# Gate weights asked for earlier, v and u placed otherwise in two units, and the last out projection in two contraction halves

## The chip, the cores and the metric

The kernel runs on one Trainium2 chip, on all 8 cores, each with its own share of the batch: 4 prompt sequences of 2048 positions and 2 sample streams of 32. The metric is the device time of the slowest core in microseconds (us), the median of several runs.

## The reference

Two layers of one mixer, each followed by a LayerNorm. In each layer:

```python
h = jnp.einsum('bsd,de->bse', x, w_in)
u, v, ga, bv, bg, gb = jnp.split(h, ...)              # 512 columns each
u = jax.nn.gelu(u); v = layer_norm(jax.nn.gelu(v), a_ln_g, a_ln_b)
y_a = u * spatial_gating(v, a_ws, a_bias) * jax.nn.silu(ga)
a = bv * jax.nn.sigmoid(bg)
c, new_hist = depthwise_causal_conv(conv_hist, a, b_conv_w, b_conv_b)   # width 31
y_b = jax.nn.silu(layer_norm(c, b_ln_g, b_ln_b)) * jax.nn.silu(gb)
y = jnp.einsum('bse,ed->bsd', jnp.concatenate([y_a, y_b], axis=-1), w_out)
x_new = layer_norm(ALPHA * x + y, post_ln_g, post_ln_b)
```

Outputs are x after both layers for prompt and sample rows, the last 30 rows of a, and the sample's v.

## The kernel before

The work is cut into 32 units of 512 positions, 16 of layer 0 and 16 of layer 1 (`LU` = 16, `NU` = 32). The "seam" is the passage from unit 15 to unit 16, where all weights change. The sample rows ride along in units 0 to 3 and 16 to 19: names with s or z are theirs.

Each engine has its own program, written out by hand, that loops over the units; semaphores tie them together. In unit n TensorE does the blocks bg, bv and gb (four groups of 8 matmuls of 128x512 each), then the out projection of unit n - 1 in two parts with a part of the depthwise convolution of unit n behind each, then v, the statistics matmuls of the convolution's LayerNorm, u, ga, and the spatial gating (SGU). Unit 0 has no out projection and its convolution stands behind u. The out projection of unit 31 ends the program (`pe_out`, L522 to L535).

PSUM is a ring of eight banks. The order in which keys are added to the ring (L133 to L170) gives each group its bank; a group waits (`pe_free`, L369) until the engine that reads the group eight places ahead of it has cleared it: ScalarE (A) or VectorE (D).

ScalarE reads the blocks with tanh, Silu or Gelu, reads the convolution (L667, L668), scales v into vn (`act_vn`, L736), squares the residual rows (`act_out`, L613) and applies Silu to the normalised convolution (`act_cs`, L594). DVE makes a2T from bv (L903), sums the convolution (`dve_csum`, L932 to L941), makes rstd (`dve_rstd`, L974 and L955 to L967), normalises (`dve_cnorm`, L1026, L1028), makes the SGU product (`dve_sgu`, L1043), yB (`dve_yb`, L831), adds the residual (L859) and does the two steps of the norm (`dve_norm`, L845, L848). POOL makes the moments of a row block (L1140 to L1150), the rstd of v (`pool_vrstd`, L1179, L1181), u times ga (L1195) and yA (L1206).

The queues: POOL's (q0) loads all weights (`pool_weight`, L1112), xT in layer 0 and writes x1b. SP's (q1) does the shuffle for the convolution (`sp_shuffle`, L1338: eight transfers, then two copies that shift the rows, L1342), the same for the sample rows (L1349, L1353), residual loads and stores (L1403, L1394), the unshuffle that brings the convolution into yB's order (`sp_unshuffle`, L1362), the transposed xT of layer 1 (L1320) and the convolution history (L1442, L1444). Each queue is in order, and SP waits in it. `act_gb` (L645) writes sgb, which yB of the unit before reads, so it waits for that yB.

In the prologue POOL asks for bg, bv, gb, v, u and WmT. Then, in unit 0, it waits for the copies of both shuffles before it asks for ga, xT of unit 1, o0 and o1:

```python
                if n == 0:
                    for h in range(2):
                        e.wait_ge(s_sb[h], 16)
                    e.wait_ge(z_sb, 16)
                    pool_weight(e, 0, "ga")
```

## Time and profile before

| | us |
|---|---|
| median of 3 runs | 2107.76 |
| lowest, highest | 2107.74, 2108.62 |
| profiled execution | 2110.5 |
| its span on the slowest core (core 5) | 2108.7 |
| spans of the eight cores | 2093.3 to 2108.7 |
| PE, DVE, ACT, POOL busy | 94%, 63%, 51%, 40% |
| mean granted clock of TensorE, per core | 0.981 to 0.985 |

The times in a trace count from the start of that core's span. An idle time in brackets is that of the engine just ahead of the row, with what ended it. A row of a queue (SPq, or a DMA of POOL) is the issue, not the transfer.

### The profile page before, as it was taken

The numbers are of one execution on the slowest core, as the hardware profiler recorded it, in microseconds if no ns is written. First come the engines' busy times: TensorE is split into PE (matmuls) and PEld (weight loads), VectorE is DVE, ScalarE is ACT, GpSimd is POOL, SyncE is SP. The second block draws the span as 40 slices with busy tenths as digits, with TensorE's granted clock in tenths as the row PEclk, the third lists the DMA queues.
The fourth block names the chain that finished last, engine by engine and source line by source line (L and its number), as shares of the span: only waits on it lengthen the run. The fifth ranks groups of instructions, "written<-read, shape, count | busy, mean of one in ns | idle before, by whom it ended". The sixth has DMA issues, their size and how long they took to land.

```text
span 2108.7 us, 51894 instructions; the slowest of 8 cores (2093.3 to 2108.7 us)
## 1 busy us (share of the span) xinstructions
PE 1991.6 (94%) x18466; PEld 966.8 (46%) x18466; DVE 1322.0 (63%) x2359; ACT 1077.1 (51%) x2235; POOL 841.9 (40%) x1262
## 2 busy tenths in 40 slices
PE   5699999999999999999979999999999999999994
PEld 2344444444444444444434444444444444444441
DVE  2266676666667666666644776666766666676665
ACT  1355555455555555545534564545555454555542
POOL 1143354344345434434533433433442443344244
PEclk9899999999999999999989999999999999999997
DMA  9854554544554454457678334334333333433322
GB/s 149 155 149 136 142 145 147 142 119 133 146 152 136 147 138 133 134 142 172 160 157 184 122 118 117 115 122 132 127 122 118 125 109 122 133 129 126 111 107 77
DMA packets 159901, 282.01 MB, mean 134 GB/s; under 512 B 88160, under 2 KB 92128, under 8 KB 155808
## 3 DMA queue, kind: packets, MB, share of 16 engines
q1 hardware_dynamic: 143088, 227.56, 33.5%
q0 software_dynamic: 16560, 51.16, 14.6%
q8 instruction: 150, 2.46, 0.5%
q14 instruction: 103, 0.84, 0.1%
HBM read 140.40 MB, written 85.54 MB: 107 GB/s over the span
## 4 chain that ended last, share of the span: by engine, by line
PE 84%; DMA 6%; DVE 3%; issue 2%; ACT 2%; SPq 1%; POOL 0%; DVEq 0%; POOLq 0%; ACTq 0%
PE pb L386 46%; PE pb L533 21%; PE pb L411 9%; PE pb L438 6%; DMA ncp<-alast 2%; DMA Sb<-a2T 1%; DMA w_gb<-wb 1%; ACT tmpa L745 1%; DMA w_ga<-wb 1%; SPq L1362 1%; DVE yT L831 1%; PE pb L471 1%; DMA za<-cch 1%; PE pb L503 1%; DMA csq<-cT 0%
## 5 line engine op out<-in xcount | busy, mean ns | idle before, releaser
L533 PE MATMUL pb<-w_o,yT 128*128 128x512 bf16 x2048 | 459.7, 383 | 31.3 <-DVE yT L831 30.9
L859 DVE SCALAR_TENSOR_TENSOR xres<-xres,pb 128x512 f32<-128x512 f32 x256 | 173.1, 686 | 289.5 <-PE pb L533 289.1
L533 PEld LDWEIGHTS pb<-w_o,yT 128*128 128x128 bf16 x2048 | 199.3, 99 | 278.3 <-issue 49.3
L613 ACT ACTIVATE nt_a<-xres 128x512 bf16<-128x512 f32 x256 | 162.0, 633 | 273.8 <-DVE xres L859 273.7
L1140 POOL TENSOR_TENSOR psc<-pst 128x2 f32<-128x2 f32 x128 | 60.7, 474 | 592.9 <-ACT nt_a L613 583.8
L1195 POOL TENSOR_TENSOR tT<-tT,tmpa 128x512 f32<-128x512 f32 x128 | 169.5, 1353 | 268.0 <-ACT tmpa L745 268.0
L386 PE MATMUL pb<-xT,w_bg 128*128 128x512 bf16 x1024 | 228.0, 381 | 35.0 <-DMA w_bg<-wb 19.3
L386 PE MATMUL pb<-xT,w_ga 128*128 128x512 bf16 x1024 | 229.0, 382 | 18.9 <-DMA w_ga<-wb 18.9
L386 PE MATMUL pb<-xT,w_bv 128*128 128x512 bf16 x1024 | 229.0, 382 | 6.3 <-DVE tmpa L1043 4.0
L386 PE MATMUL pb<-xT,w_u 128*128 128x512 bf16 x1024 | 226.4, 379 | 0.5 <-issue 0.5
L411 PE MATMUL pb<-w_v,xT 128*128 128x512 bf16 x1024 | 226.6, 379 | 0.0
L386 PE MATMUL pb<-xT,w_gb 128*128 128x512 bf16 x1024 | 226.3, 379 | 0.0
L645 ACT ACTIVATE sgb<-pb 128x512 f32<-128x512 f32 x128 | 76.0, 597 | 281.5 <-PE pb L386 236.5
L903 DVE SCALAR_TENSOR_TENSOR a2T<-tmpa,pb 128x512 bf16<-128x512 f32 x128 | 88.5, 691 | 208.6 <-PE pb L386 206.5
L845 DVE SCALAR_TENSOR_TENSOR xres<-xres,psc,pg 128x1024 f32<-128x1024 f32 x128 | 164.1, 1282 | 31.4 <-POOL prs L1150 29.4
L848 DVE SCALAR_TENSOR_TENSOR xres<-xres,prs,pbb 128x1024 f32<-128x1024 f32 x128 | 164.4, 1285 | 14.4
L386 PEld LDWEIGHTS pb<-xT,w_bg 128*128 128x128 bf16 x1024 | 98.2, 98 | 154.0 <-issue 41.5
L386 PEld LDWEIGHTS pb<-xT,w_ga 128*128 128x128 bf16 x1024 | 100.6, 99 | 141.2 <-issue 22.8
L1206 POOL TENSOR_TENSOR yT<-tmpa,tT 128x512 bf16<-128x512 f32 x128 | 159.3, 1277 | 11.4 <-DVE tmpa L1043 11.4
L386 PEld LDWEIGHTS pb<-xT,w_bv 128*128 128x128 bf16 x1024 | 100.7, 98 | 129.0 <-issue 10.4
L386 PEld LDWEIGHTS pb<-xT,w_gb 128*128 128x128 bf16 x1024 | 99.8, 98 | 120.4 <-issue 0.8
L386 PEld LDWEIGHTS pb<-xT,w_u 128*128 128x128 bf16 x1024 | 99.9, 98 | 114.9 <-issue 0.9
(161 smaller groups left out, 2683.3 us busy)
## 6 DMA issues: line engine op xcount, KB each, us to landing
xres<-xp SPq DMA_DIRECT2D x64, 512.0 KB, 8.3
csq<-cT SPq DMA_DIRECT2D x128, 256.0 KB, 2.4
x1f<-xres SPq DMA_DIRECT2D x64, 512.0 KB, 2.7
xres<-x1f SPq DMA_DIRECT2D x64, 512.0 KB, 6.2
...
Sb<-a2T SPq DMA_DIRECT2D x256, 68.0 KB, 2.1
...
```

The lines of the kernel that those rows point to most:

```text
L386: ins = e.matmul(bank(key)[:, :], lhsT=W[kind][:, k, 128 * m:128 * m + 128], rhs=x[:, k, :], start=(k == 0), stop=(k == 7))
L411: ins = e.matmul(bank(key)[:, :], lhsT=x[:, k, 128 * j:128 * j + 128], rhs=W["v"][:, k, :], start=(k == 0), stop=(k == 7))
L438: ins = e.matmul(bank((n, "conv", 2 * R + q // 2))[32 * j:32 * j + 32, c0:c0 + TH], lhsT=Wst[rows, g, i, :], rhs=Sb[rows, g, 2 * i:2 * i + ...
L533: ins = e.matmul(bank(key)[:, :], lhsT=yT[:, k, 128 * j:128 * j + 128], rhs=W["o0" if n2 == 0 else "o1"][:, k, :], start=(k == 0), stop=(k ...
L613: e.activation(out=junk[:, n2, :], in_=xres[j][:, 512 * n2:512 * n2 + 512], func=AF.Square, accum_out=pst[:, j, 1, n2:n2 + 1]).then_inc(s_ ...
L645: e.activation(out=b_gb(m), in_=bank(key)[:, :], func=AF.Silu).then_inc(s_ev["A"], 1)
L845: e.scalar_tensor_tensor(out=xr[:], in0=xr[:], scalar=psc[:, j, 0:1], in1=pg[:], op0=ALU.subtract, op1=ALU.mult).then_inc(s_wb, 1)
L848: e.scalar_tensor_tensor(out=xr[:], in0=xr[:], scalar=prs[:, j:j + 1], in1=pbb[:], op0=ALU.mult, op1=ALU.add).then_inc(s_xo, 1)
L859: e.scalar_tensor_tensor(out=xres[j][:, 512 * n2:512 * n2 + 512], in0=xres[j][:, 512 * n2:512 * n2 + 512], scalar=ALPHA, in1=bank(key)[:, ...
L903: ins = e.scalar_tensor_tensor(out=a2seg[:, m::4, 15:15 + TT // 2], in0=by_phase(b_tanh(m)), scalar=1.0, in1=by_phase(bank(key)[:, :]), op ...
L1195: e.tensor_tensor(out=b_u(m), in0=b_u(m), in1=b_ga(m), op=ALU.mult).then_inc(s_um, 1)
L1206: e.tensor_tensor(out=yT[:, m, :], in0=b_sgu(m), in1=b_u(m), op=ALU.mult).then_inc(s_ya, 1)
```

## The change

POOL asks for ga of layer 0 right behind u, ahead of WmT, and in unit 0 no longer waits for the sample rows' copy. In units 16 and 31 (`early_v`) v stands ahead of the out projection of the unit before, with its Gelu, statistics and vn, and u stands behind the convolution, ahead of the statistics matmuls. In unit 31 DVE does the SGU products between convolution channels 1 and 2 of its normalisation, and the last norm of unit 30 behind it; SP stores and loads that row block at the end. The out projection of unit 31 runs the first half of the contraction (yA) for all eight banks, then the second (yB).

```diff
+    early_v = {LU, NU - 1}
...
         ring_block(n, "gb", "A")
+        if n in early_v:
+            ring_block(n, "v", "A")
...
-        ring_block(n, "v", "A")
-        if n:
+        if n in early_v:
+            ring_block(n, "u", "A")
             ring_stats(n)
...
+        def pe_out_last(e, un):
+            n = un.n
+            keys = [(n, "out", i) for i in range(8)]
+            for key in keys:
+                pe_free(e, key)
+            for k in range(4):
+                e.wait_ge(s_ya, 4 * n + k + 1)
+                for i, key in enumerate(keys):
+                    e.matmul(bank(key)[:, :], lhsT=yT[:, k, 128 * (i // 2):128 * (i // 2) + 128],
+                             rhs=W["o0" if i % 2 == 0 else "o1"][:, k, :], start=(k == 0), stop=False)
+            e.wait_ge(s_yb, 4 * n + 4)
+            for i, key in enumerate(keys):
+                for k in range(4, 8):
+                    ins = e.matmul(bank(key)[:, :], lhsT=yT[:, k, 128 * (i // 2):128 * (i // 2) + 128],
+                                   rhs=W["o0" if i % 2 == 0 else "o1"][:, k, :], start=False, stop=(k == 7))
+                ins.then_inc(s_grp, 1)
...
+            if n in early_v:
+                act_v(e, un)
+                act_vn(e, un)
...
-            dve_norm(e, un, 3)
+            if n < NU - 2 or n == NU - 1:
+                dve_norm(e, un, 3)
...
-            if n:
+            if n in early_v:
+                dve_vbn(e, un)
+                dve_vshift(e, un)
+                dve_out(e, units[n - 1], un)
+                dve_rstd(e, un)
+            elif n:
...
-            dve_cnorm(e, un)
-            dve_sgu(e, un)
+            if n == NU - 1:
+                dve_cnorm(e, un, range(2))
+                dve_sgu(e, un)
+                dve_cnorm(e, un, range(2, 4))
+                dve_norm(e, units[n - 1], 3)
+            else:
+                dve_cnorm(e, un)
+                dve_sgu(e, un)
...
             pool_weight(e, 0, "u")
+            pool_weight(e, 0, "ga")
...
-                    e.wait_ge(z_sb, 16)
-                    pool_weight(e, 0, "ga")
...
+                if n in early_v:
+                    pool_vrstd(e, un)
                 if n:
                     pool_out(e, units[n - 1])
...
+            sp_store(e, units[-2], range(3, 4))
+            sp_xload(e, units[-1], range(3, 4))
             sp_store(e, units[-1])
```

POOL in the prologue and unit 0, before (WmT is the SGU matrix, sm the rstd of v, w_o both halves of the out weights):

```order
L1112 DMA w_gb<-wb 128x4096
L1112 DMA w_v<-wb 128x4096
L1112 DMA w_u<-wb 128x4096
L1241 DMA WmT<-a_wsT 128x1024 x2
L1112 DMA w_ga<-wb 128x4096
L1117 DMA xT<-xpT 128x4096
L1112 DMA w_o<-wb 128x4096 x2
```

and changed:

```order
L1161 DMA w_gb<-wb 128x4096
L1161 DMA w_v<-wb 128x4096
L1161 DMA w_u<-wb 128x4096
L1161 DMA w_ga<-wb 128x4096
L1291 DMA WmT<-a_wsT 128x1024 x2
L1166 DMA xT<-xpT 128x4096
L1161 DMA w_o<-wb 128x4096 x2
```

ga's request has moved ahead of WmT's; POOL's wait now stands between WmT and xT.

PE in unit 16, from gb to ga, before (xa is the sample's x, csq the sums of the convolution):

```order
L386 MATMUL pb<-xT,w_gb 128x512 x32
L399 MATMUL pb<-xa,w_gb 128x64 x32
L533 MATMUL pb<-w_o,yT 128x512 x32
L438 MATMUL pb<-Sb,Wst 32x256 x128
L533 MATMUL pb<-w_o,yT 128x512 x32
L438 MATMUL pb<-Sb,Wst 32x256 x128
L411 MATMUL pb<-w_v,xT 128x512 x32
L471 MATMUL pb<-csq,onesb 128x256 x4
L386 MATMUL pb<-xT,w_u 128x512 x32
L399 MATMUL pb<-xa,w_u 128x64 x32
L386 MATMUL pb<-xT,w_ga 128x512 x32
```

and changed:

```order
L393 MATMUL pb<-xT,w_gb 128x512 x32
L406 MATMUL pb<-xa,w_gb 128x64 x32
L418 MATMUL pb<-w_v,xT 128x512 x32
L540 MATMUL pb<-w_o,yT 128x512 x32
L445 MATMUL pb<-Sb,Wst 32x256 x128
L540 MATMUL pb<-w_o,yT 128x512 x32
L445 MATMUL pb<-Sb,Wst 32x256 x128
L393 MATMUL pb<-xT,w_u 128x512 x32
L406 MATMUL pb<-xa,w_u 128x64 x32
L478 MATMUL pb<-csq,onesb 128x256 x4
L393 MATMUL pb<-xT,w_ga 128x512 x32
```

v's 32 matmuls have moved ahead of the out projection of unit 15, and the statistics behind u.

DVE in unit 31, from the normalisation to yB, before:

```order
L1026 TENSOR_TENSOR cT<-cT,mean_sb 128x512
L1028 TENSOR_TENSOR cT<-cT,rstd_b 128x512
L1026 TENSOR_TENSOR cT<-cT,mean_sb 128x512
L1028 TENSOR_TENSOR cT<-cT,rstd_b 128x512
L1026 TENSOR_TENSOR cT<-cT,mean_sb 128x512
L1028 TENSOR_TENSOR cT<-cT,rstd_b 128x512
L1026 TENSOR_TENSOR cT<-cT,mean_sb 128x512
L1028 TENSOR_TENSOR cT<-cT,rstd_b 128x512
L1043 SCALAR_TENSOR_TENSOR tmpa<-pb,cvec,Bt 128x512 x4
L831 TENSOR_TENSOR yT<-csq,sgb 128x2x256 x4
```

and changed:

```order
L1064 TENSOR_TENSOR cT<-cT,mean_sb 128x512
L1066 TENSOR_TENSOR cT<-cT,rstd_b 128x512
L1064 TENSOR_TENSOR cT<-cT,mean_sb 128x512
L1066 TENSOR_TENSOR cT<-cT,rstd_b 128x512
L1081 SCALAR_TENSOR_TENSOR tmpa<-pb,cvec,Bt 128x512 x4
L1064 TENSOR_TENSOR cT<-cT,mean_sb 128x512
L1066 TENSOR_TENSOR cT<-cT,rstd_b 128x512
L1064 TENSOR_TENSOR cT<-cT,mean_sb 128x512
L1066 TENSOR_TENSOR cT<-cT,rstd_b 128x512
L882 SCALAR_TENSOR_TENSOR xres<-xres,psc,pg 128x1024
L885 SCALAR_TENSOR_TENSOR xres<-xres,prs,pbb 128x1024
L868 TENSOR_TENSOR yT<-csq,sgb 128x2x256 x4
```

The SGU products stand in the middle of the normalisation now, and the last norm of unit 30 has come in behind it, ahead of yB.

## Rows read from the trace of the kernel before

**Rows 1.** Waits of PE, core 5: us in total, times, longest.

```profile
PE pb L533 <- DVE yT L831: 30.9, 5, 13.4
PE pb L386 <- DMA w_ga<-wb: 18.9, 1, 18.9
```

**Rows 2.** Timeline, 0 to 135 us, core 5: start us, us, engine, line, operation.

```profile
57.96 1.35 SPq L1342 DMA_DIRECT2D Sb<-Sb  x2
...
61.73 2.68 PE L438 MATMUL pb<-Sb,Wst 64*32 64x256 bf16 x169
...
68.91 0.53 POOL L1112 DMA_DIRECT2D w_ga<-wb  x1 [50.09 <-DMA xa<-xa]
...
74.12 2.93 ACT L736 ACTIVATE vn<-tmpa,sm 128x512 bf16<-128x512 f32 x4 [11.84 <-DVE sm L1010]
...
83.65 0.69 DVE L941 TENSOR_TENSOR csq<-csq 128x512 bf16<-128x512 f32 x1
...
85.46 9.83 PE L386 MATMUL pb<-xT,w_ga 128*128 128x512 bf16 x32 [18.94 <-DMA w_ga<-wb]
...
96.72 0.61 PE L471 MATMUL pb<-csq,onesb 128*128 128x256 bf16 x4
...
98.28 7.08 PE L386 MATMUL pb<-xT,w_bg 128*128 128x512 bf16 x32
```

**Rows 3.** DMA issues, 0 to 130 us: tiles, queue, count, KB each, median us to landing.

```profile
w_v<-wb POOLq DMA_DIRECT2D x1, 1024.0 KB, 28.8
w_u<-wb POOLq DMA_DIRECT2D x1, 1024.0 KB, 35.3
```

**Rows 4.** DMA queues, 44 to 48 us: packets, MB, share of 16 engines.

```profile
q0 software_dynamic: 66, 0.41, 65.5%
q1 hardware_dynamic: 70, 0.14, 22.4%
```

**Rows 5.** Timeline of core 5, SP and PE, 79 to 128 us.

```profile
79.33 17.30 SPq L1403 DMA_DIRECT2D xres<-xp  x4
...
96.72 6.08 SPq L1442 DMA_DIRECT2D ncs<-alast  x2
...
107.07 3.88 SPq L1362 DMA_DIRECT2D csq<-cT  x4
...
127.91 7.07 PE L533 MATMUL pb<-w_o,yT 128*128 128x512 bf16 x32
```

**Rows 6.** Timeline of core 5 at the seam, PE and DVE.

```profile
1064.20 1.10 PE L399 MATMUL pb<-xa,w_gb 128*128 128x64 bf16 x32
...
1073.97 2.57 DVE L831 TENSOR_TENSOR yT<-csq,sgb 128x512 bf16<-128x512 f32 x4
...
1076.79 9.11 PE L533 MATMUL pb<-w_o,yT 128*128 128x512 bf16 x32 [11.50 <-DVE yT L831]
...
1147.58 9.55 PE L533 MATMUL pb<-w_o,yT 128*128 128x512 bf16 x32 [4.00 <-DVE yT L831]
```

**Rows 7.** Timeline of core 5 at the seam, POOL and SP.

```profile
1108.21 1.15 POOL L1112 DMA_DIRECT2D w_o<-wb  x2
...
1123.06 14.92 SPq L1362 DMA_DIRECT2D csq<-cT  x4
```

**Rows 8.** Timeline of core 5 in unit 31, DVE, SP and PE.

```profile
2053.09 0.42 DVE L974 SCALAR_TENSOR_TENSOR nt_a<-pb,nt_a 128x256 f32<-128x256 f32 x1
...
2066.38 3.04 SPq L1362 DMA_DIRECT2D csq<-cT  x4
...
2071.33 4.20 DVE L831 TENSOR_TENSOR yT<-csq,sgb 128x512 bf16<-128x512 f32 x4 [2.12 <-DMA csq<-cT]
...
2075.78 16.56 PE L533 MATMUL pb<-w_o,yT 128*128 128x512 bf16 x64 [13.42 <-DVE yT L831]
```

**Rows 9.** Line 1362 (the unshuffle of unit 15), 1030 to 1080 us.

```profile
L1362 SPq DMA_DIRECT2D csq<-cT x4: 485/543/1290, 1045.0 to 1047.5; - x4
DMA to landing us min/median/max: 26.0/26.2/26.4
```

More of the change, by code:

```diff
@@ L147, in build_nc @@
                     pb.add((n, "conv", CONV_ORDER[m]), "A")
-        ring_block(n, "v", "A")
-        if n:
+        if n in early_v:
+            ring_block(n, "u", "A")
             ring_stats(n)
-        ring_s_conv(n, 0)
-        ring_block(n, "u", "A")
-        ring_s_conv(n, 1)
+        else:
+            ring_block(n, "v", "A")
+            if n:
+                ring_stats(n)
+            ring_s_conv(n, 0)
+            ring_block(n, "u", "A")
+            ring_s_conv(n, 1)
         if n == 0:
@@ L561, in pe_program @@
                 pe_in_block(e, un, "gb")
+                if n in early_v:
+                    pe_v(e, un)
                 if n:
@@ L565, in pe_program @@
                         pe_conv(e, un, (part,))
-                pe_v(e, un)
-                if n:
+                if n in early_v:
+                    pe_in_block(e, un, "u")
                     pe_stats(e, un)
-                if n in after1:
-                    pe_s_conv(e, after1[n], 0)
-                pe_in_block(e, un, "u")
-                if n in after1:
-                    pe_s_conv(e, after1[n], 1)
+                else:
+                    pe_v(e, un)
+                    if n:
+                        pe_stats(e, un)
+                    if n in after1:
+                        pe_s_conv(e, after1[n], 0)
+                    pe_in_block(e, un, "u")
+                    if n in after1:
+                        pe_s_conv(e, after1[n], 1)
                 if n == 0:
@@ L584, in pe_program @@
                     pe_s_out(e, after2[n])
-            pe_out(e, units[-1], range(4))
+            pe_out_last(e, units[-1])
         def act_cs(e, un):
@@ L768, in act_unit @@
                     act_conv(e, un, (part,))
-            act_v(e, un)
-            if n:
+            if n in early_v:
+                act_u(e, un)
                 act_mean(e, un)
-            if n in after1:
-                act_s_conv(e, after1[n], 0)
-            act_u(e, un)
-            act_vn(e, un)
-            if n in after1:
-                act_s_conv(e, after1[n], 1)
+            else:
+                act_v(e, un)
+                if n:
+                    act_mean(e, un)
+                if n in after1:
+                    act_s_conv(e, after1[n], 0)
+                act_u(e, un)
+                act_vn(e, un)
+                if n in after1:
+                    act_s_conv(e, after1[n], 1)
             if n == 0:
@@ L1017, in dve_s_vshift, with dve_cnorm @@
                                    op0=ALU.mult, op1=ALU.mult).then_inc(z_vsh, 1)
-        def dve_cnorm(e, un):
+        def dve_cnorm(e, un, rs=range(4)):
             n, TH = un.n, TT // 2
@@ L1023, in dve_cnorm @@
             rstd = rstd_b[:, 0:TH].unsqueeze(1).broadcast_to([128, 2, TH])
-            for r in range(4):
+            for r in rs:
                 c = halves(cb(r))
@@ L1091, in dve_unit @@
                 dve_rstd(e, un)
-            dve_cnorm(e, un)
-            dve_sgu(e, un)
+            if n == NU - 1:
[3 more added lines that the diff above has]
+                dve_norm(e, units[n - 1], 3)
+            else:
+                dve_cnorm(e, un)
+                dve_sgu(e, un)
             if n in after1:
@@ L1279, in pool_program @@
                     pool_weight(e, 1, "o1")
-                pool_vrstd(e, un)
+                if n not in early_v:
+                    pool_vrstd(e, un)
                 if n == LU - 1:
@@ L1387, in sp_s_store, with sp_store @@
             e.dma_start(out=ys if l else x1f[ROWS:ROWS + NS, :], in_=xres_s).then_inc(z_xst, 16)
-        def sp_store(e, un):
+        def sp_store(e, un, js=range(4)):
             n = un.n
-            for j in range(4):
+            for j in js:
                 r = un.row0 + 128 * j
@@ L1394, in sp_store, with sp_xload @@
                 e.dma_start(out=(yp if un.layer else x1f)[r:r + 128, :], in_=xres[j][:]).then_inc(s_xst[j], 16)
-        def sp_xload(e, un):
+        def sp_xload(e, un, js=range(4)):
             n = un.n
-            for j in range(4):
+            for j in js:
                 r = un.row0 + 128 * j
@@ L1423, in sp_program @@
                     sp_s_xload(e, after2[n])
+                soon = range(3 if n == NU - 1 else 4)
                 if n:
-                    sp_store(e, units[n - 1])
+                    sp_store(e, units[n - 1], soon)
                 if n in after3:
@@ L1436, in sp_program @@
                     sp_params(e, 1)
-                sp_xload(e, un)
+                sp_xload(e, un, soon)
                 if un.last or n in host:
```

3 lines of the change are left out of this document (2 added, 1 removed).

## The prediction

> **What bounds the kernel now.** I read the page's head first (the engines' shares and the span), then the waits of TensorE, then the timeline around each long wait. The slowest core spans 2108.7 us, and TensorE waits in only a few places: 30.9 us in five waits ahead of an out projection, for DVE's yT, and once 18.9 us for ga's weights [rows 1]. Everything else is a steady loop of matmuls that the change leaves alone. So the change is worth what it gets out of three stretches: unit 0, the seam (units 15 to 17) and the end. Sums are made against the profiled execution (2110.5 us, span 2108.7); the median of the runs shown, 2107.76, is 2.7 lower, and I carry the difference over to it.
>
> **Unit 0: ga's weights asked for early.** Now conv starts at 61.73 and is done at 66.5; ga starts at 85.46 after 18.94 idle, and its 32 matmuls take 9.83 instead of the 7.07 of a later block [rows 2, 5], which is a low clock for the first ones. ga's request leaves POOL at 68.91, since POOL waited for the sample rows' shuffle. After the change it leaves at about 17.8. The loads land one after the other: v 28.8 after its issue, u 35.3 after its own, half a microsecond later, so one block costs 35.3 + 0.5 - 28.8 = 7.0 us of the DMA engines [rows 3], and ga lands at about 17.2 + 35.3 + 7.0 = 59.5 to 61. It is there before conv is.
>
> It isn't free. SP's queue moves the conv shuffle at the same time, and its last part lands at 57.96, when the copy that shifts the rows is issued [rows 2]. Between 44 and 48 us the load queue (q0) moves 66 packets and SP's (q1) 70, while q0 takes 65.5% of the engines' time and q1 22.4% [rows 4]: packet for packet, and a weight packet is the larger one. q1 still has more packets to go than q0, so all of ga's 7.0 us goes ahead of the shuffle's end: 57.96 + 7.0 = 65.0. The bounds are 0 (q1 isn't held up) and 7.6. With the copy (issued 58.0 and 58.7, conv started at 61.73, its landing hidden by u's matmuls; I take 2.6 from issue to landing as for a shuffle without load, so 60.6) conv then starts at 67.6 instead of 61.73, after 5.9 us idle. The Trainium skill, "DMA: Bandwidth & Descriptors", section "Issuing engines are not separate DMA queues", says that DMAs of any engine run on the same 16 DMA engines and interleave; by that rule, too, the early request slows the shuffle, and the trace agrees (65.5% + 22.4% of the engines busy in those four microseconds).
>
> POOL now waits for the prompt rows' copies alone and is released at 58.7 + 7.0 + 2.6 = 68.3 instead of 68.91. From its release to vn it is 74.12 - 68.91 = 5.2, less 0.5 for ga's issue that has gone: vn at 73.0, 1.1 earlier than now. vn, the conv evacuations and the sums end 84.34 - 74.12 = 10.2 later [rows 2]: 83.2. ga runs on TensorE from about 73 to 83, and ScalarE gets to its first evacuation (a table load and one activation, 1.9) at 83.7. The statistics start at 84.2 instead of 96.72, unit 1 at 85.9 instead of 98.28 [rows 2]. **Term: -12.4**; ends -16.5 (shuffle not held up: statistics at 80.2) and -8 (copy and conv slowed too, 4 more).
>
> Behind it, in unit 1, out(0) starts at 127.91 and needs the unshuffled yB. SP issues residual loads for 17.30 us, then the sample history for 6.08, then the unshuffle at 107.07 [rows 5], landing about 7 after its last issue: 117.7. TensorE will want yB at 127.91 - 12.4 - 2.6 = 112.9. ga's 7.0 us has left that backlog, so SP is free at 102.8 - 7.1 = 95.7 and the unshuffle lands at 106.3: hidden, with 6.6 to spare. If the backlog doesn't shrink at all, it lands at 113.4 plus what the sample shuffle loses, since POOL's next loads no longer wait for it; that is the third rival.
>
> **Seam: v(16) ahead of out(15).** Now TensorE finishes gb(16) with its sample part at 1065.2 and idles 11.50 until out(15) at 1076.79; yB comes at 1073.97 to 1076.5 [rows 6]. Put there, v's four blocks take 6.9 (a block's 7.07 overlaps the next by some 0.15). But the ring of eight banks gives v2 the bank of the sample bv, which DVE clears just ahead of yB (1073.87), and v3 that of gb0, which ScalarE clears after yB. So two blocks (3.5) fill the gap, the clock falls after 5 us idle as it does now, and out(15) starts at about 1077.6. TensorE arrives at out(16) 6.9 - 0.8 = 6.1 earlier, less what the clock takes: about 5.5, that is 1138.1 instead of 1147.58 - 4.00.
>
> It then waits. out(16) already waits 4.00 for yB [rows 6], and yB for the unshuffle, whose issue takes SP 14.92 us because q1 crawls under o0's and o1's loads, asked for at 1108.21 [rows 7]. Those loads, and SP's residual loads and sample history, all stand behind the last norm of out(15). That norm comes later: ScalarE now does vn(16), 2.93 as in unit 0 [rows 2], between the last v and the first square of out(15), and POOL's moments and DVE's norms wait for the squares. Part of it is caught up before norm 3; I take 2.0 later (bounds 0 and 2.93 with as much for DVE's statistics of v, 4). So yB(16) and out(16) come 2.0 later than now. **Term: +2.0**; ends -5.5 (out(16) not held) and +4.
>
> **End: v(31) ahead of out(30), norms moved, out(31) in halves.** v(31) and out(30) only change places (6.9 each). The statistics follow u now, not v, and u ends at 2053.7, where TensorE ends it on its way to ga and SGU, which aren't moved. DVE has neither norm 3 nor the v statistics ahead of rstd any more, so it starts rstd as soon as ScalarE has the mean, at 2055.4 instead of 2053.09 [rows 8]. rstd is 4.4, two cnorm are four operations of 0.69 [rows 2]: they end at 2062.7. The four SGU products (3.0) end at 2065.7, cnorm 2 and 3 at 2068.5. Their Silu and the second pair's issue follow: landing at 2069.7 + 1.2 + 2.4 = 2072.8. Now the four issues start at 2066.38 and yB starts at 2071.33, with 4.20 for four products while POOL writes yA [rows 8]. After the change yA is done at about 2069 and yB needs 2.6: 2075.4, against 2075.53. So yB isn't earlier. The gain is in the halves: k 0 to 3 of all eight banks run before yB (from 2065.8, when the last SGU bank is cleared, 6.9 or 9 at a low clock), and behind yB each bank has four matmuls left, not eight. The first two banks are full 3.4 us earlier if the clock is low as in the 16.56 us of now, and 5.8 earlier if the first half has warmed it. From there POOL's moments and DVE's norms set the pace, as they do now. **Term: -4.8**; ends -1 (yB late by a further 3.8) and -7.
>
> **Sum:** -12.4 + 2.0 - 4.8 = -15.2, so 2110.5 becomes 2095.3 and the median 2107.76 becomes **2092.5**.
>
> **The rivals.**
> (1) The seam pays in full: out(16) isn't held, because the unshuffle is issued earlier on cores with less traffic. For it: ScalarE reaches the Silu of cnorm 5 us earlier. Against: the issue is stuck in q1's traffic, not in the Silu [rows 7]. -12.4 - 5.5 - 4.8: 2085.1.
> (2) The shuffle of unit 0 isn't held up, q1 being a queue of its own. For it: q1's share rises over the stretch. Against [rows 4]. -16.5 + 2.0 - 4.8: 2088.5.
> (3) The backlog takes back two thirds of unit 0: POOL's xT(1), o0 and o1 now run beside the sample shuffle, on whose landing SP waits before it issues pg, the residual loads and the unshuffle. With 8 us of loss out(0) starts at 123.7: -4.2 + 2.0 - 4.8 = -7.0: 2100.8.
> (4) The end gains nothing (yB 4.8 late, DVE's SGU products being ahead of cnorm 2 and 3): -10.4: 2097.4.
> (5) Slower: at the seam the last unshuffle part of unit 16, issued now at 1137.4, falls behind a full load queue, as that of unit 15 did (issued 1047.5, landed 26.4 later, at 1073.9 [rows 9]). It would be issued at 1139.4, land at 1165.8, and out(16) start at 1168.6, 21 later than now: -12.4 + 21 - 4.8 = +3.8, with a clock dip +4.3: 2112.1. It decides for slower from a landing 17 us later than now. Against: after o1 nothing is asked for on q0 there.
>
> **How the numbers follow.** Forecast 0.42, (1) 0.17, (2) 0.13, (3) 0.15, (4) 0.09, (5) 0.04. A measurement of this kernel tells about 0.2% (4.2 us) from no change. All cases but (5) are faster; the forecast's own range from its ends is 2087 to 2098. The range of 2083 to 2101 takes in (1), (2), (4) and most of (3). Faster by over 0.2%: 0.89; within it, the far end of (3): 0.07; slower: 0.04.
>
> **What the profile after would show.** Right: no wait for ga; a wait of 4 to 7 us ahead of conv(0); unit 1 starting at 84 to 88; two v blocks in the seam's gap, then a wait ahead of out(16) of 8 to 12 us; the last 32 matmuls behind yB alone. Wrong, if conv(0) still starts at 62, if out(0) in unit 1 waits for yB, if out(16) waits less than 4, or if yB(31) comes more than 2 us earlier or later relative to the end of SGU(31).

## The result, and the profile after

Over 20 runs of each, the median is 2105.89 us where the kernel before has 2110.89, and the ratio is **0.9984**, with a 95% interval of 0.9976 to 0.9991. The medians are over all runs, while this ratio and every ratio below leave out the runs in which the cores of one die showed a lower clock. The kernel is 0.16% faster: the interval excludes 1, but the size is inside the 0.2% that I had called no change. I had forecast 15.2 us less (0.9928), and 2105.89 is beyond the upper end of my range, 2101. In the profiled executions the slowest core spans 2103.4 us after and 2108.7 before, and the mean of the eight spans is 2098.6 and 2103.6.

Unit 0 of core 5 first: the timeline of TensorE's engine, which answers to [rows 2, 5].

```profile
65.60 6.51 PE L445 MATMUL pb<-Sb,Wst 64*32 64x256 bf16 x256 [7.75 <-DMA Sb<-Sb]
72.05 7.08 PE L393 MATMUL pb<-xT,w_ga 128*128 128x512 bf16 x32
...
84.35 8.58 PE L393 MATMUL pb<-xT,w_bg 128*128 128x512 bf16 x32
97.87 9.18 PE L393 MATMUL pb<-xT,w_bv 128*128 128x512 bf16 x32 [4.93 <-DVE tmpa L1081]
...
115.74 7.07 PE L540 MATMUL pb<-w_o,yT 128*128 128x512 bf16 x32
```

ga waits for nothing, the convolution starts at 65.60 instead of 61.73, and unit 1 starts at 84.35 instead of 98.28. On this core out(0) doesn't wait. The seam on the same core, the same view:

```profile
1050.88 1.10 PE L406 MATMUL pb<-xa,w_gb 128*128 128x64 bf16 x32
1051.81 3.62 PE L418 MATMUL pb<-w_v,xT 128*128 128x512 bf16 x16
1055.89 3.61 PE L418 MATMUL pb<-w_v,xT 128*128 128x512 bf16 x16 [0.46 <-DVE alast L960]
1059.34 7.07 PE L540 MATMUL pb<-w_o,yT 128*128 128x512 bf16 x32
...
1089.44 1.19 PE L478 MATMUL pb<-csq,onesb 128*128 128x256 bf16 x4 [4.32 <-DVE csq L978]
...
1134.21 9.82 PE L540 MATMUL pb<-w_o,yT 128*128 128x512 bf16 x32 [9.51 <-DVE yT L868]
```

out(15) starts 8.5 us behind the sample's gb, where it was 12.6 [rows 6], and out(16) starts 83.3 behind it, where it was 83.4. What v had filled is waited for later: 4.32 ahead of the statistics matmuls, which had no such wait before, and 9.51 ahead of out(16), where it was 4.00. In unit 31, DVE's timeline from rstd to yB:

```profile
2050.57 0.43 DVE L1001 TENSOR_TENSOR csq<-rstd_b 128x256 f32<-128x256 f32 x1
2051.10 1.30 DVE L1003 TENSOR_TENSOR csq<-csq 128x256 f32<-128x256 f32 x1
2052.51 1.30 DVE L1005 SCALAR_TENSOR_TENSOR rstd_b<-csq,rstd_b 128x256 f32<-128x256 f32 x1
2053.91 1.57 DVE L1064 TENSOR_TENSOR cT<-cT,mean_sb 128x512 f32<-128x512 f32 x1
2055.59 1.56 DVE L1066 TENSOR_TENSOR cT<-cT,rstd_b 128x512 f32<-128x512 f32 x1
2057.08 0.68 DVE L1064 TENSOR_TENSOR cT<-cT,mean_sb 128x512 f32<-128x512 f32 x1
...
2058.47 2.72 DVE L1081 SCALAR_TENSOR_TENSOR tmpa<-pb,cvec,Bt 128x512 f32<-128x512 f32 x4
2061.11 1.35 DVE L1064 TENSOR_TENSOR cT<-cT,mean_sb 128x512 f32<-128x512 f32 x1
2062.57 1.57 DVE L1066 TENSOR_TENSOR cT<-cT,rstd_b 128x512 f32<-128x512 f32 x1
2064.06 1.75 DVE L1064 TENSOR_TENSOR cT<-cT,mean_sb 128x512 f32<-128x512 f32 x1
...
2070.90 2.59 DVE L868 TENSOR_TENSOR yT<-csq,sgb 128x512 bf16<-128x512 f32 x4 [1.71 <-DMA csq<-cT]
```

and POOL's, in the same stretch (its products of u and ga, then yA):

```profile
2050.63 5.98 POOL L1244 TENSOR_TENSOR tT<-tT,tmpa 128x512 f32<-128x512 f32 x4 [4.66 <-ACT tmpa L775]
2059.42 5.84 POOL L1255 TENSOR_TENSOR yT<-tmpa,tT 128x512 bf16<-128x512 f32 x4 [2.81 <-DVE tmpa L1081]
```

Laid over each other, the two show it: DVE's operations take 1.3 to 1.75 us while POOL multiplies and 0.43 to 0.69 when it doesn't; the SGU products alone, one of whose inputs stands in PSUM, keep their 0.7 each beside yA. In the kernel before, POOL started those products only when DVE was at the last operation of its normalisation (SGU(31) is L503, core 5; the L1028 row is from DVE's timeline):

```profile
2057.94 2.93 ACT L736 ACTIVATE vn<-tmpa,sm 128x512 bf16<-128x512 f32 x4 [2.81 <-DVE sm L1010]
2061.27 1.08 PE L503 MATMUL pb<-WmT,vn 128*64 128x128 bf16 x32
2062.87 0.69 DVE L1028 TENSOR_TENSOR cT<-cT,rstd_b 128x512 f32<-128x512 f32 x1
2063.03 5.32 POOL L1195 TENSOR_TENSOR tT<-tT,tmpa 128x512 f32<-128x512 f32 x4 [8.23 <-ACT tmpa L745]
```

TensorE in unit 31 after the change, from the statistics on:

```profile
2045.71 0.38 PE L478 MATMUL pb<-csq,onesb 128*128 128x256 bf16 x2 [1.16 <-DVE csq L978]
...
2053.62 1.08 PE L510 MATMUL pb<-WmT,vn 128*64 128x128 bf16 x32
2061.45 8.73 PE L552 MATMUL pb<-w_o,yT 128*128 128x512 bf16 x32 [6.74 <-DVE tmpa L1081]
2073.64 7.07 PE L557 MATMUL pb<-w_o,yT 128*128 128x512 bf16 x32 [3.47 <-DVE yT L868]
```

The last 32 matmuls stand behind yB alone, as they should, but yB ends 19.9 us behind the start of SGU(31), where it was 14.3 before, in the mean of the cores.

**Where the time went, by stage.** I read the start of six operations, and the end of DVE's last one, from the timeline of each core, and take means over the eight cores (the second column has behind the slash the standard deviation between the cores, called spread below). "bv(1)" is that block of unit 1. "Seam" is from the sample's gb in unit 16 to the sample's out in unit 18; "middle" from there to SGU(31); "end" from SGU(31) to DVE's last operation.

| | unit 1 starts | bv(1) to out(0) | seam | middle | end | span, mean | slowest |
|---|---|---|---|---|---|---|---|
| before | 97.1 | 18.2 / 0.5 | 192.6 | 801.6 | 41.4 | 2103.6 | 2108.7 |
| after | 83.8 | 18.2 / 1.7 | 195.8 | 803.6 | 43.1 | 2098.6 | 2103.4 |

At the start of the seam's stretch the changed kernel is 11.9 us ahead, the seam takes 3.2 back, and what follows 3.7: 2.0 in the middle and 1.7 at the end. One profiled execution stands behind each row of such a table.

### The profile page after: what moved, and what is told of

Same layout as the page of the kernel before. It is cut to its first block, busy times and chain, and to the rows that moved or that the text cites. A ratio compares the mean times of both kernels' runs of the same rounds, so it can differ in the third digit from the quotient of the medians.

```text
span 2103.4 us, 51897 instructions; the slowest of 8 cores (2090.1 to 2103.4 us)
## 1 busy us (share of the span) xinstructions
PE 1996.3 (95%) x18466; PEld 968.7 (46%) x18466; DVE 1333.2 (63%) x2359; ACT 1075.8 (51%) x2235; POOL 844.7 (40%) x1262
## 4 chain that ended last, share of the span: by engine, by line
PE 81%; DMA 6%; DVE 5%; issue 3%; ACT 2%; SPq 1%; POOL 1%; DVEq 0%; POOLq 0%; ACTq 0%
PE pb L393 45%; PE pb L540 20%; PE pb L418 9%; PE pb L445 5%; DMA Sb<-a2T 2%; DMA ncp<-alast 2%; DMA w_gb<-wb 1%; ACT tmpa L775 1%; PE pb L510 1%; SPq L1413 1%; ACT vn L766 1%; DVE yT L868 1%; PE pb L478 1%; DMA za<-cch 1%; DVE csq L1003 1%
## 5 line engine op out<-in xcount | busy, mean ns | idle before, releaser
L540 PE MATMUL pb<-w_o,yT 128*128 128x512 bf16 x1984 | 441.3, 381 | 8.6 <-DVE yT L868 8.3
L540 PEld LDWEIGHTS pb<-w_o,yT 128*128 128x128 bf16 x1984 | 192.0, 98 | 245.1 <-issue 20.5
L418 PEld LDWEIGHTS pb<-w_v,xT 128*128 128x128 bf16 x1024 | 97.7, 98 | 122.4 <-issue 9.2
```

The source lines that it names most:

```text
L418: ins = e.matmul(bank(key)[:, :], lhsT=x[:, k, 128 * j:128 * j + 128], rhs=W["v"][:, k, :], start=(k == 0), stop=(k == 7))
L540: ins = e.matmul(bank(key)[:, :], lhsT=yT[:, k, 128 * j:128 * j + 128], rhs=W["o0" if n2 == 0 else "o1"][:, k, :], start=(k == 0), stop=(k ...
```

## The experiments

All edits are against the kernel before or the changed one, as said. The stages of all runs stand in one table behind the last; ratios are to the kernel before, run beside it on the same chip, with 95% intervals.

**One part at a time.** a_ga has the two edits of POOL alone, b_seam `early_v = {LU}`, c_endplace `early_v = {NU - 1}` with DVE's and SP's edits of unit 31, d_halves this line alone:

```diff
-            pe_out(e, units[-1], range(4))
+            pe_out_last(e, units[-1])
```

> The kernel before with the change of unit 0 alone: ga asked for behind u, no wait for the sample rows' copy; seam, unit 31 and the last out projection as before. Theory (the two traces, stage by stage): unit 0 gained 11.9 us at the start of the seam in the mean of eight cores and all of it is kept to the end: 12 us faster, a ratio of 0.9943 (0.993 to 0.9955); the seam's stretch (sample gb of unit 16 to the sample's out) and the end last as long as before within 1.5 us. Rival (an earlier unit 0 is given back later, in other transfers or in the core's own spread): at most 6 us faster, 0.997 or above, with the seam's stretch over 4 us longer.

> The kernel before with the change of the seam alone: v and its statistics ahead of the out projection in unit 16 only. Theory: the stretch from the sample gb of unit 16 to the sample's out is 3 us longer in the mean of the cores (0 to 8 on single ones), with a wait of 8 to 10 us ahead of out(16) where it was 4: ratio 1.0015 (1.000 to 1.003). Rival (the loss belongs to unit 0's shift, which brought other traffic to the seam): the stretch is 3 to 6 us shorter, ratio 0.998.

> The kernel before with the new placement of unit 31 alone (v ahead of out(30), u behind the convolution, SGU products between channels 1 and 2 of the normalisation, norm 3 of unit 30 behind it); the out projection of unit 31 whole, as before. Theory (placement costs what the halves gain and more, since POOL's four products u times ga now run beside DVE's rstd and normalisation and slow them): from the start of SGU(31) to DVE's end some 47 us where it is 41.7, DVE's operations of the normalisation at 1.3 to 1.75 us beside POOL's products, where they are 0.69; 8 us slower in all, ratio 1.004 (1.0025 to 1.005). Rival (the placement is neutral, as I forecast, and the halves gain nothing): within 1.5 us of before, 0.9993 to 1.0007.

> The kernel before with the last change alone: the out projection of unit 31 in two contraction halves. Theory: yB comes as before (14.3 us behind the start of SGU(31)), the second half is 32 matmuls in 7.1 us, TensorE ends 9 us sooner, DVE some 5 us sooner, since POOL's moments and DVE's norms then set the pace: ratio 0.9977 (0.997 to 0.9985). Rival (the halves gain nothing, because every row block is full only near the end of the second half): within 1.5 us of before.

Measured: a_ga 0.9990 (0.9965 to 1.0015), b_seam 1.0028 (1.0016 to 1.0039), c_endplace 1.0040 (1.0020 to 1.0060), d_halves 0.9994 (0.9983 to 1.0006). In stages: unit 1 starts 12.5 earlier in a_ga, but the spread between cores from bv(1) to out(0) is 3.3 us, on two cores the stretch is 25.4 instead of 18, and the slowest core gains 4.9 where the mean gains 8.9. Neither its theory (0.9943) nor its rival came: the seam isn't longer, as the rival had it. One of the eight runs behind its ratio, 2130.53, lifts it; the other seven lie between 2103.81 and 2113.05. b_seam's seam is 3.6 longer, and its theory held. c_endplace loses 2.6 in the middle and 5.1 at the end: its theory held, with this on core 5 (the tile cT on DVE in unit 31, nanoseconds as min/median/max):

```profile
L1064 DVE TENSOR_TENSOR cT<-cT,mean_sb x4: 1570/1660/1751, 2050.0 to 2061.4; 128x512 f32<-128x512 f32 x4
```

where the kernel before has

```profile
L1026 DVE TENSOR_TENSOR cT<-cT,mean_sb x4: 683/684/693, 2057.9 to 2062.1; 128x512 f32<-128x512 f32 x4
```

d_halves gained 1.4 at the end, not 5: its ratio is that of its rival, for another reason. Its timeline of TensorE and DVE says why:

```profile
2062.43 8.94 PE L552 MATMUL pb<-w_o,yT 128*128 128x512 bf16 x32 [7.38 <-POOL yT L1248]
...
2064.05 4.21 DVE L868 TENSOR_TENSOR yT<-csq,sgb 128x512 bf16<-128x512 f32 x4 [2.13 <-DMA csq<-cT]
...
2071.21 7.07 PE L557 MATMUL pb<-w_o,yT 128*128 128x512 bf16 x32
```

The first half can't start before yA, after 7.4 us idle, and takes 8.94 for 32 matmuls where the second half takes 7.07. The stretches of the same core show the granted clock, in the third column from the right, behind the busy time of each engine:

```profile
2062.40:2065.00 2.60, 2.57 (x7) 0.95 (x8) 0.95 (x1) 0.00 (x0) 2.60 (x3) 0.50 0.39 158
2065.00:2068.00 3.00, 3.00 (x13) 1.23 (x12) 3.00 (x4) 0.00 (x0) 1.41 (x1) 0.79 0.00 0
2068.00:2071.00 3.00, 3.00 (x16) 1.35 (x15) 0.26 (x1) 0.00 (x0) 0.00 (x0) 1.00 0.02 5
```

That is 0.50 in the first 2.6 us, the lower level of 1.2 GHz, a stretch with both levels, and 1.00, the upper level of 2.4 GHz. The half ends at 2071.2, 3 us after yB.

**The end: is it POOL beside DVE?** g_whole undoes the split of the normalisation in the changed kernel; h_hold also keeps POOL off it:

```diff
         def pool_um(e, un):
             n = un.n
+            if n == NU - 1:
+                e.wait_ge(s_cn, 8 * n + 8)
...
-                dve_cnorm(e, un, range(2))
-                dve_sgu(e, un)
-                dve_cnorm(e, un, range(2, 4))
+                dve_cnorm(e, un)
+                dve_sgu(e, un)
```

> The changed kernel with DVE's normalisation of unit 31 in one piece ahead of the SGU products again; v, norm 3 and the halves as in the change. Theory (POOL's products beside DVE are what makes the normalisation slow, not only the order): rstd and the first normalisation operations still take 1.3 to 1.6 us, yB ends 18 us behind the start of SGU(31), where the changed kernel has 19.9 and before 14.3; DVE's end is within 1 us of the changed kernel's 43.1. Rival (the split order alone is to blame): the normalisation's operations are 0.69 and 0.42 and yB ends 15 us or less behind SGU(31).

> As g_whole, and POOL's four products u times ga of unit 31 wait until DVE has done the normalisation, so that they can't run beside it. Theory: every rstd and normalisation operation is back at 0.42 and 0.69 us, the normalisation is done 4 us sooner than in g_whole, yB ends 14.5 us behind SGU(31)'s start (13.5 to 16); the second half of the out projection still starts at +18 to +19.5, because the first half at a low clock (8.9 us) starts only with yA, and DVE ends at 41 to 43. Rival (DVE's operations are slow for another reason: the buffers, or the matmuls beside them): they stay over 1.2 us with POOL idle.

Measured, with one profiled execution of each and no ratio: in g_whole yB ends 18.0 behind the start of SGU(31), and operations of rstd and normalisation still take 1.30 and 1.57 where POOL's products run beside them:

```profile
2044.59 0.42 DVE L1001 TENSOR_TENSOR csq<-rstd_b 128x256 f32<-128x256 f32 x1
2045.12 1.30 DVE L1003 TENSOR_TENSOR csq<-csq 128x256 f32<-128x256 f32 x1
...
2047.93 1.57 DVE L1064 TENSOR_TENSOR cT<-cT,mean_sb 128x512 f32<-128x512 f32 x1
```

In h_hold they don't (the groups of DVE by line in unit 31, busy and mean ns):

```profile
L868 DVE TENSOR_TENSOR yT<-csq,sgb 128x512 bf16<-128x512 f32 x4 | 4.8, 1271 | 0.0
L1081 DVE SCALAR_TENSOR_TENSOR tmpa<-pb,cvec,Bt 128x512 f32<-128x512 f32 x4 | 3.0, 751 | 3.0 <-POOL tT L1245 3.0
L1066 DVE TENSOR_TENSOR cT<-cT,rstd_b 128x512 f32<-128x512 f32 x4 | 2.8, 692 | 0.4
...
L885 DVE SCALAR_TENSOR_TENSOR xres<-xres,prs,pbb 128x1024 f32<-128x1024 f32 x1 | 2.1, 2101 | 0.1
...
L1005 DVE SCALAR_TENSOR_TENSOR rstd_b<-csq,rstd_b 128x256 f32<-128x256 f32 x2 | 0.9, 426 | 0.2
```

That DVE's operations are slow beside POOL's products is shown: with POOL waiting, every operation of the normalisation is back at 0.69 and of rstd at 0.42. But yB ended at +18.5, not at +14.5: it and norm 3 of unit 30 (its second step takes 2.10 where it takes 1.28 alone) now run beside yA, so the contention has only moved. The end is 41.7 and 42.0, where the changed kernel has 43.1. What norm 3 costs by standing ahead of yB wasn't tried by itself. Two rows of other kernels agree: yB took 4.20 beside yA before [rows 8] and 2.59 alone after. The Trainium skill, "SBUF — State Buffer", section "Who interferes with whom", says that a DVE instruction with two SBUF inputs contends with a GpSimd instruction that reads SBUF, and that one with at most one such input doesn't, outside the modes that use two ports. The trace agrees: 0.69 becomes 1.57 for two inputs in SBUF, and the four SGU products of the changed kernel (L1081), with one input in PSUM and one in SBUF, take 743 to 745 ns each, though only the first ends before POOL's yA begins.

**The tail behind yB.** j_tail is ga early and halves, and DVE adds all residuals of unit 31 before the first norm:

```diff
-                if j:
+                if j and n < NU - 1:
                     dve_norm(e, un, j - 1)
...
-            dve_norm(e, un, 3)
+            for j in range(0 if n == NU - 1 else 3, 4):
+                dve_norm(e, un, j)
```

> e_ga_halves, with DVE adding all four residual row blocks of unit 31 before the first norm. Theory (behind yB it is the chain of POOL's moments and DVE's norms, 4.7 us for each row block, that sets the end; POOL's small operations take 0.2 us and 1.3 beside a norm): the moments of the first blocks are done while DVE still adds residuals, and from SGU(31)'s start to DVE's end it is 37.3 us (36.8 to 38.2) where e_ga_halves has 39.7: a ratio 0.001 lower. Rival (the first norm's delay is carried to the end): 39.7 or more.

Measured: 0.9959 (0.9939 to 0.9980), and an end of 39.0, only 0.7 less than the 39.7 of the kernel that it is built on. The moments of two blocks were done before the first norm, as hoped, but those of the last two ran beside norms, and there POOL's operations take 1.05 to 1.62 instead of 0.2 to 0.6, so that each later norm waits 1.59 for them. I had priced them too low.

**The seam.** n_vn_late is b_seam with vn moved:

```diff
                 act_v(e, un)
-                act_vn(e, un)
...
+                act_vn(e, un)
                 act_u(e, un)
                 act_mean(e, un)
```

> b_seam, with ScalarE scaling v into vn behind out(15)'s squares and not ahead of them. Theory (vn stands between v and the first square, and everything that out(16) waits for stands behind the norms of out(15)): from yB(15) to the last norm's end the stretch is 35.2 us in b_seam on cores 3 and 5, 30.7 to 32 in before, and 31 to 32 here; the seam's stretch from the sample gb to the sample's out loses the 3.6 us that b_seam had put on (192.6 before, 196.2 in b_seam), 190 to 193.5. Rival (the norms aren't what delays out(16), but the loads' traffic): the norms come 4 us earlier and the seam's stretch stays over 195.

Measured: 1.0021 (1.0007 to 1.0034). From the start of yB(15) to that of the last norm's second step it is 33.1 us on cores 3 and 5, where b_seam has 35.2 and before 30.7 to 31.1. So vn costs 2.1 of the 4.2; DVE's statistics of v, which have also moved ahead of the residuals, are what is left there, argued and not tried. The seam is 193.8. Since kernels with one and the same seam give 189.9 to 195.7 here (14 profiles, mean 192.1), and those with the changed one 195.3 to 198.9 (5 profiles, mean 196.7), the cost of the seam's change is about 4.6 us, and one profile of n_vn_late can't say how much of it went.

**What follows unit 0.** f_ga_wait is a_ga with POOL's wait for the sample copy kept, ahead of xT, o0 and o1. i_xt_first has halves too, and the wait between xT and o0. In p_o_behind the wait, o0 and o1 stand behind POOL's rstd of v:

```diff
                     for h in range(2):
                         e.wait_ge(s_sb[h], 16)
...
-                if n == 0:
-                    pool_weight(e, 0, "o0")
-                    pool_weight(e, 0, "o1")
...
                     pool_vrstd(e, un)
+                if n == 0:
+                    e.wait_ge(z_sb, 16)
+                    pool_weight(e, 0, "o0")
+                    pool_weight(e, 0, "o1")
```

> ga asked for early as in a_ga, but POOL still waits for the sample rows' copy before it asks for xT of unit 1, o0 and o1. Theory (out(0) is late on some cores of a_ga because those 3 MB run beside the sample shuffle, on which SP waits before all that is behind it): the sample copy is issued 7 to 9 us behind the shuffle's first part and not 18 to 20, the stretch from bv(1) to out(0) is 18.2 us on every core, with a spread under 1, where a_ga had 20.8 and 3.3; the mean of the spans is 2 to 3 us below a_ga's, unless bg(1) waits up to 3 us for xT. Rival (out(0)'s lateness has another cause, such as the weights ahead): the stretch stays at 20 or above with a spread over 2.

> e_ga_halves, with POOL waiting for the sample rows' copy between xT of unit 1 and o0: xT is asked for at once, o0 and o1 once the sample shuffle is through. Theory (f_ga_wait lost its 9 us only by xT's lateness, and it is o0's and o1's 2 MB that hold the sample shuffle up): unit 1 starts at 83 to 85, the sample copy is issued 11 to 14 us behind the copy of the prompt rows, not 18 to 20, and the stretch from bv(1) to out(0) is 18.2 us with a spread under 1; 1 to 2 us less than e_ga_halves in the mean of the spans, a ratio to before of 0.993 to 0.996. Rival (o0 and o1 come too late, or the residual loads then stand beside them): out(0) waits 3 us or more on half of the cores, ratio 0.997.

> e_ga_halves, with o0 and o1 asked for behind POOL's rstd of v in unit 0, and there behind the sample rows' copy. Theory (i_xt_first and f_ga_wait lost their 9 to 13 us because POOL's rstd of v, and with it vn and all that ScalarE evacuates, stood behind the wait for the sample copy; the wait itself helps): vn of unit 0 starts at 72 to 74, unit 1 at 83 to 85, as in e_ga_halves, and the stretch from bv(1) to out(0) is 17 to 18.5 us with a spread under 1, where the kernels with o0 and o1 asked at once have 18.2 to 21.6 with 1.4 to 3.3; mean of the spans 2 us below those, ratio 0.994 (0.9925 to 0.996). Rival (the spread of out(0) isn't o0's and o1's doing; f_ga_wait and i_xt_first merely came late enough to hide it): out(0) still waits 3 us or more on at least two cores, ratio as e_ga_halves or j_tail, 0.9946 to 0.996.

Measured: f_ga_wait 0.9992 (0.9969 to 1.0014), i_xt_first 1.0010 (0.9998 to 1.0022), p_o_behind 1.0016 (0.9994 to 1.0038). In the first two out(0) doesn't wait (18.0 and 17.5, spreads 0.9 and 0.5), but unit 1 starts at 93.0 and 97.7: not for xT, as I had it, since TensorE's two longest waits in i_xt_first are these (core 5, 60 to 130 us):

```profile
PE pb L406 <- ACT csq L698: 9.8, 1, 9.8
PE pb L445 <- DMA Sb<-Sb: 4.7, 1, 4.7
```

ScalarE reads the convolution only behind vn, and vn stood behind the wait, through POOL's rstd of v: it starts at 82.97 on core 5, and at 72.82 in e_ga_halves. So the line of the change that takes the wait for `z_sb` away is worth 8.4 us of unit 1's start beside an early ga (93.0 in f_ga_wait, 84.6 in a_ga). And p_o_behind shows that the coverage of out(0) in those two came from the later unit 1: with unit 1 at 82.8, out(0) waits on seven of eight cores. SP's rows of core 5 show where the time went, in p_o_behind

```profile
84.28 15.50 SPq L1448 DMA_DIRECT2D xres<-xp  x4
...
101.99 13.01 SPq L1407 DMA_DIRECT2D csq<-cT  x4
```

and in the changed kernel:

```profile
91.22 2.28 SPq L1454 DMA_DIRECT2D xres<-xp  x4
...
98.12 4.09 SPq L1413 DMA_DIRECT2D csq<-cT  x4
```

o0 and o1, asked for at 79.47 and landing 19.1 us later, now run beside the residual loads, which take 15.50 us to issue, and the last part of the unshuffle leaves at about 115 and not at 102. From issue to landing a part of the unshuffle takes 11.1 us, hardly more than the 10.7 of the changed kernel (6.8 before). My theory fell: of the three places tried for o0 and o1, asking at once is the best.

r_rstd_first puts the rstd of v first instead (o0 and o1 as in the change):

```diff
                 if n == 0:
+                    pool_vrstd(e, un)
                     for h in range(2):
                         e.wait_ge(s_sb[h], 16)
...
-                if n not in early_v:
+                if n and n not in early_v:
                     pool_vrstd(e, un)
```

> e_ga_halves, with POOL's rstd of v in unit 0 ahead of its wait for the prompt rows' copies. Theory (in unit 0 that rstd stands in POOL behind the copy, though DVE's statistics of v are done at 55; vn waits for it to 72.8, and behind vn stand all of ScalarE's convolution reads): vn starts at 62 to 63, unit 1 at 80.5 to 82.5 where e_ga_halves has 83.3, since TensorE's ga, which starts behind conv at 72 to 73, then sets the end; the rest is as in e_ga_halves, out(0) waiting on some cores: ratio 0.9935 to 0.9965. Rival (what unit 0 gains is lost again in out(0)'s wait for the unshuffle, which doesn't come earlier): unit 1 starts sooner, but out(0) at 116 or later in the mean, as in e_ga_halves.

Measured: 0.9984 (0.9968 to 1.0000). vn starts at 60.4 and unit 1 at 81.0, 2.3 earlier than without; bv(1) starts 4.2 earlier (92.5, where it was 96.7). But out(0) starts at 118.9: on every core it waits (26.4, spread 0.4), on core 5 so:

```profile
PE pb L540 <- DVE yT L868: 8.4, 1, 8.4
```

The rival held. Behind unit 0 the unshuffle, and yB behind it, set a floor for out(0): it starts at 115.5 to 119.1 in the mean of the cores in all the kernels with an early ga and o0 and o1 asked for at once, though unit 1 starts at 80.7 to 84.6 in them, and an earlier unit 1 than the change's has bought nothing.

**Together.** e_ga_halves has ga early and the halves, seam and unit 31 as before; e_again is the same kernel measured again, and after_again the changed one; k_all joins i_xt_first and j_tail.

> Two parts together, ga asked for early and the last out projection in halves; seam and unit 31 placed as before. Theory (parts add up, since they are 2000 us apart): the eight cores' spans 9 us below before for ga and 1.4 for the halves, in the mean, 10.4 in all; the slowest core gains less, 6 to 8, since out(0) waits on some cores: ratio 0.9965 (0.995 to 0.998), below the changed kernel's 0.9984. Rival (the seam's and unit 31's placement are worth something beside an early ga): not faster than the changed kernel, 0.9984 or above.

> e_ga_halves once more, beside the two versions built on it. Theory (ga early and the halves alone are faster than before, and than the changed kernel): ratio 0.996 or below with an interval that ends below 0.998, the spans' mean 10 us or more below before. Rival (the first measurement of 0.9946 was the chip's luck): 0.998 or above.

> The changed kernel once more, in the same call as the two versions that leave its seam and unit 31 as before. Theory (its seam costs 3 us and its placement in unit 31 some 5.4 over the halves alone): it keeps its 0.9984 (0.997 to 0.9995), 0.3 to 0.5% above p_o_behind, and out(0) waits on one or two of the eight cores. Rival (the difference between the calls was the chip's): within 0.1% of p_o_behind.

> What the runs so far speak for together: ga early, o0 and o1 behind the sample copy, halves, and all residuals before the first norm of unit 31; seam and unit 31 placed as before. Theory (parts add up): mean of the spans 13 us below before, ratio 0.993 (0.991 to 0.996), faster than the kernel before and than the changed one. Rival (the slowest core doesn't follow the mean): 0.997 or above.

Measured: e_ga_halves **0.9946** (0.9924 to 0.9967) and again **0.9957** (0.9942 to 0.9973), medians 2102.48 and 2101.30 where the kernel before, beside it, has 2112.91 and 2111.18, from six runs each of this kernel. The mean of the spans fell by 16.6 and 15.7, more than the 10.4 that I had expected: 2.7 of the 16.6 lie in the seam, which neither part touches. The changed kernel again gave 0.9995 (0.9970 to 1.0020), below p_o_behind and not 0.3 to 0.5% above it, as I had expected; k_all gave 1.0014 (0.9999 to 1.0029) where I had expected 0.993, since it has i_xt_first's wait and its late unit 1 (97.5). So the change without its seam and its placement in unit 31 beats both kernels. q_o_tail and s_rstd_tail, which add j_tail's order to p_o_behind and r_rstd_first, gave 1.0010 (0.9982 to 1.0038), where I had expected 0.9935, and 0.9964 (0.9950 to 0.9978), where I had expected 0.993 to 0.996, with an end of 39.1 and 39.0. The seam of s_rstd_tail is 195.6 with nothing changed in it, which shows how much that stage varies by itself.

| | unit 1 starts | bv(1) to out(0) | seam | middle | end | span, mean | slowest |
|---|---|---|---|---|---|---|---|
| a_ga | 84.6 | 20.8 / 3.3 | 191.7 | 801.8 | 41.5 | 2094.7 | 2103.8 |
| b_seam | 96.3 | 17.7 / 0.9 | 196.2 | 801.6 | 41.5 | 2105.4 | 2115.3 |
| c_endplace | 96.8 | 18.7 / 1.2 | 191.7 | 804.2 | 46.5 | 2112.1 | 2130.2 |
| d_halves | 97.1 | 18.0 / 0.5 | 190.6 | 801.5 | 40.0 | 2098.5 | 2110.5 |
| g_whole | 83.4 | 18.7 / 1.4 | 197.5 | 803.6 | 41.7 | 2099.6 | 2106.7 |
| h_hold | 83.1 | 19.9 / 2.2 | 198.9 | 803.6 | 42.0 | 2102.0 | 2111.5 |
| j_tail | 84.1 | 21.6 / 2.7 | 190.1 | 801.7 | 39.0 | 2091.0 | 2101.9 |
| n_vn_late | 96.6 | 17.9 / 0.5 | 193.8 | 801.6 | 41.6 | 2103.0 | 2110.5 |
| f_ga_wait | 93.0 | 18.0 / 0.9 | 192.0 | 801.6 | 41.5 | 2101.4 | 2109.7 |
| i_xt_first | 97.7 | 17.5 / 0.5 | 195.7 | 801.5 | 39.9 | 2106.8 | 2115.6 |
| p_o_behind | 82.8 | 25.5 / 3.4 | 193.9 | 801.6 | 39.9 | 2099.9 | 2112.3 |
| r_rstd_first | 81.0 | 26.4 / 0.4 | 191.6 | 801.8 | 39.7 | 2094.7 | 2105.7 |
| e_ga_halves | 83.3 | 19.3 / 2.4 | 189.9 | 801.8 | 39.7 | 2087.0 | 2095.5 |
| e_again | 83.0 | 20.7 / 2.8 | 190.1 | 801.8 | 39.7 | 2087.9 | 2096.9 |
| after_again | 83.7 | 19.1 / 1.9 | 195.3 | 803.5 | 43.1 | 2097.9 | 2105.8 |
| k_all | 97.5 | 17.9 / 0.5 | 194.0 | 801.5 | 39.1 | 2104.8 | 2108.8 |
| q_o_tail | 82.4 | 24.2 / 2.5 | 190.3 | 801.5 | 39.1 | 2097.6 | 2113.6 |
| s_rstd_tail | 80.7 | 26.3 / 1.4 | 195.6 | 801.8 | 39.0 | 2097.5 | 2102.7 |

## Why the prediction was wrong

**Unit 0: the size right, partly by luck.** -12.4 was forecast, and 11.9 had been gained when the seam began (10 in the mean over the eight profiles with an early ga and o0 and o1 asked for at once, r_rstd_first and s_rstd_tail left out, against the five with ga late). Two errors cancel in it. The shuffle is held up by 3.9 us on core 5, less than the 7.0 I took, with a wait of 3.8 to 7.8 ahead of the convolution on the eight cores, so unit 1 starts 1.6 us earlier there than I had it (84.35, not 85.9). On the other side, out(0) gives some of it back: in the mean of the cores it starts 10.9 us earlier, where unit 1 starts 13.3 earlier. This is the third rival in part. I had out(0) covered by 6.6 us. It is covered by nothing: the residual loads went fast (2.28 us of issue), but the sample copy was issued at 83.98, not at 66.11, and the next xT, asked for at 102.8, runs beside the unshuffle. On most cores it lands just in time, on some of them up to 7 us late. Since the slowest of eight cores counts, a_ga's slowest core keeps less of the gain than the mean does (4.9 of 8.9).

**Seam: right in kind, too small.** +2.0 was forecast with a bound of +4; 3.2 came in the profile, 4.6 by the five profiles against the fourteen. The first links of the chain are the ones I named: vn and the statistics of v put the norms off. I had them 2.0 later; relative to yB(15) they are 4.1 to 4.4 later in b_seam. That o0, o1 and the unshuffle carry this on to out(16) is argued from the rows, not tried. Counted from the sample's gb, out(16) itself is 1.7 us later in the mean of the cores (81.3, before 79.7), close to the 2.0; the rest falls behind it, and on core 5 it is a ga(17) of 9.70 us where it took 7.07, and a wait of 3.55 ahead of it where it was 2.39. That v would fill only two blocks of the gap was wrong, all four run there, and the wait that this brings ahead of the statistics, 4.32 on core 5, was missing.

**End: this is the step that failed.** -4.8 was forecast and +3.7 came, 8.5 us of the 10 or so that the sum was off. By the stages of the runs 7.7 of it is the new placement, which I had put at nothing, and 0.8 the halves.

As to the placement, "The four SGU products (3.0) end at 2065.7, cnorm 2 and 3 at 2068.5" priced DVE at 0.69 an operation, from rows in which POOL was idle. In the kernel before ScalarE's vn kept ga back, and POOL's products began at 2063.03, as DVE ended its normalisation. The change moves vn out of the way, so they begin 3 us ahead of SGU(31) and not 1.8 behind it, and collide with rstd and normalisation. On core 5 the seven slowed operations take 6.1 us more than alone. To that comes, ahead of SGU(31) and so in the middle stage, TensorE's wait of 1.2 and 0.3 for the sums on DVE, which now stand behind norm 2. I had yB as late as before (2075.4 against 2075.53); it is 5.6 later relative to SGU(31), beyond my bound of 3.8 and past the 2 us that I had named as a sign of being wrong; c_endplace gives the placement 2.6 + 5.1 = 7.7. How the 7.7 divides between contention, DVE's order and the waits isn't settled, as h_hold takes the contention off the normalisation and the end stays at 42.0. My sum for the landing was also 0.5 us short (2069.7 + 1.2 + 2.4 is 2073.3), which is without weight.

As to the halves, in the changed kernel, where yB is late, they win back 7.7 - 3.7 = 4.0 of my 4.8, and their first half is done before yB, as I had it. But that rests on yB being late: alone they are worth 1.4 (d_halves), since in the order of before the first half waits for yA and ends 3 us after yB.

**The rivals.** The third is nearest in the number (2100.8). In the mechanism the fourth (yB 4.8 late, from DVE's order) came nearest, but I gave it 0.09, took it for the order's doing, and let it cost the halves' gain only; g_whole puts the order's share in yB's delay at 1.9 us (19.9 to 18.0). The first and the second fell: the seam didn't pay, and the shuffle was held up. The fifth fell too, since out(16) is not 21 us late.

**What stays open.** The stages account for each kernel's mean span, but the ratios of the parts don't add up well: a_ga, at 0.9990 (up to 0.9965), lies above e_ga_halves, at 0.9946 and 0.9957, by more than the 1.8 us between their ends; the run of 2130.53 is a part of that. The profiles of the three differ by 1.6 in the seam and by the waits of out(0), which fall on other cores each time. What decides on which cores the unshuffle is late isn't settled.
